# Dilated blocks on two alternating pairs of PSUM banks, and the second weight piece split ahead of rotation and substitution

## The chip, the cores and the metric

The kernel runs on one core of a Trainium2 chip. The metric is the time of one execution on the device, in microseconds, median of the runs. A profiled execution is one further run of the same program; its span goes from its first to its last instruction.

Five engines work side by side, each through its own queue in order: TensorE (PE: matmuls and transposes, PEld its weight loads), VectorE (DVE), ScalarE (ACT), GpSimd (POOL) and SyncE (SP), which here only issues the weight transfers. They wait for each other by semaphores. TensorE writes into PSUM, which has eight banks of 128 x 512 float32 words.

## The reference, cut to what matters

Two layers with 256 tokens and 1024 features. A layer normalizes its input, projects it with one wide matrix, and feeds the parts to three mixers: latent attention (A), gated DeltaNet (B) and dilated window attention (C). The change lies where C's projections and attention run, with B's triangular solve beside them.

```python
def hybrid_layer(x, ...):
    h = rms_norm(x, norm_g)
    proj = jnp.einsum('bsd,de->bse', h, w_in)
    (q_lat, kv_lat, z_a, dn_qkv, dn_a, dn_b, z_b, dil_qkv, z_c, gate_logits) = split_last(proj, IN_SPLITS)
    y_a = mla_branch(...)
    y_b = gated_deltanet_branch(...)   # per chunk of 64: triangular_solve(lower + eye, rhs)
    y_c = dilated_branch(...)          # three groups of heads: rms_norm and apply_rope on q and k, softmax, values
    ys = jnp.stack([y_a * silu(z_a), y_b * silu(z_b), y_c * silu(z_c)], axis=2)
    branch_out = jnp.einsum('bsnc,ncd->bsnd', ys, w_branch)
    mixed = jnp.sum(sigmoid(gate_logits) * branch_out, axis=2)
    return x + jnp.einsum('bsd,de->bse', mixed, w_out)
```

## The kernel before

**Units.** A layer's projections are cut into 60 units (`unit_list`). A unit multiplies half of the 1024 features (four chunks of 128) with 512 columns of weights, for both tiles of 128 tokens (t = 0 and 1). Two units, the halves of one product, accumulate into the same two PSUM banks, one for each t. The dilated branch has nine such blocks, `dil` 0 to 8, three for each of its groups g = 0, 1, 2: queries, keys, values.

| block | 0 | gate, branch | 1 | 2 | 3 | 4 | 5 | 6 | 7 | 8 | gate 1 |
|---|---|---|---|---|---|---|---|---|---|---|---|
| units | 16, 17 | 18 to 20 | 21, 22 | 23, 24 | 25, 26 | 27, 28 | 29, 30 | 31, 32 | 33, 34 | 35, 36 | 37, 38 |

All of these blocks use banks 0 and 1 (`unit_bank`, L256). At a block's first unit TensorE waits for each bank to be free, that is, for the eviction of the block before. ScalarE evicts: for queries and keys four squares with a sum (L1196) and one scaled copy into a staging buffer (L1199), for each t; for values the copy alone. Banks 2 and 3 are used in this part by steps of the DeltaNet: `dn_row` and `dn_kk` behind unit 22, `dn_X` behind unit 36, `dn_TX` behind unit 37.

**Weights.** To keep float32 accuracy each weight is used as a high and a low part, with three matmuls for a chunk (L787 to L789). A unit's weights come in two pieces, p = 0 and 1. SyncE loads a piece into one of four `raw` slots, once VectorE has split the piece four earlier (L708). ScalarE writes its high part (`w_hi`, L1130), and VectorE subtracts that from it (`w_lo`, L1464) in the step `prep`. `w_hi` and `w_lo` have five slots, so the split of a piece also waits until TensorE has used the piece five earlier. The pieces of unit u + 2 are split during unit u.

**Order.** `build_order` writes out one list of steps, and every engine runs through that list and does its own part of each step. Behind the matmuls of unit u stand: the split of piece 0 of unit u + 2; the eviction, where a block ends; the steps that `step_table` puts at u; the split of piece 1 of unit u + 2. Where the steps at u hold the marker `("ahead",)`, piece 1 is split at the marker instead of at the end. Only the first marker of a unit counts; units 24 and 41 have one.

```python
order += ahead(layer, u, 0)
if whole(u) or UNITS[u][2] == 1:
    order.append((layer, evict_step(u)))
cut = steps[u].index(("ahead",)) if ("ahead",) in steps[u] else len(steps[u])
order += [(layer, s) for s in steps[u][:cut]]
order += ahead(layer, u, 1)
order += [(layer, s) for s in steps[u][cut + 1:]]
```

**The steps beside the blocks**, with the engine of each part:

- `d_rope`: rotation of a group's queries or keys (VectorE, L1818 to L1823, four instructions); it waits for the eviction and reads the staging buffer. The next eviction of queries or keys waits for it.
- `d_rs` (GpSimd, L1937 and L1946): roots of the sums of squares. `d_scale` (GpSimd, L2098, two instructions): scaling by them, behind `d_rope`.
- `tr`: transposes (TensorE, L874), copied out by ScalarE (L1380). `sc`: scores (TensorE, L888 and L895), taken over by VectorE with the mask (L1771). `soft`: maximum (VectorE, L1779 to L1785), then four exponentials (ScalarE, L1399).
- `pT`: transposes of the probabilities (TensorE, L904), copied by ScalarE (L1380). `pv`: their product with the values (TensorE, L922 and L927), copied by ScalarE (L1389).
- `dn_S` 0 to 7, behind units 27 to 34: substitution, VectorE alone, in many small instructions (L1660 to L1666). `dn_T`, behind unit 35, ends it with a copy and two transposes (L1670 to L1672). Behind it wait ScalarE (`dn_wide`, four copies, L1313, standing ahead of its split of piece 1 of unit 37 and of the eviction of block 8) and TensorE (`dn_X`, L996, behind unit 36).

The functions that the diff touches follow.

Of the kernel before, what the change touches and what calls it, by code (L numbers as in the profile page):

```python
# [49 lines left out]
SOLVE_FIRST, SOLVE_UNITS = 27, 8  # L50
# [4 lines left out]
APART = (1, 2)  # L55
# [18 lines left out]
def unit_list():  # L74

    def halves(what, i, n):
        return [(what, i, hf, KC // 2, n) for hf in range(2)]

    def merged(n, c):

        return (halves("z", n, W) if c == 0 else []) + halves("gate", 2 * n + c, 512) + [("branch", 2 * n + c, 0, W // P, 512)]

    us = halves("latkv", 0, KV_RANK + ROPE) + halves("latq", 0, Q_RANK + 2 * H) + halves("dn", 0, W)
    us += [("qb", j, 0, Q_RANK // P, 2 * QK) for j in range(2)] + halves("dn", 1, W)
    us += [("kvb", j, 0, KV_RANK // P, 4 * HD) for j in range(2)] + halves("dn", 2, W)
    dil = [halves("dil", i, W) for i in range(3 * GROUPS)]

    us += merged(A, 0)[:2] + dil[0] + merged(A, 0)[2:]
    for d in dil[1:]:
        us += d  # L90
    us += merged(A, 1)
    for n in (C, B):
        us += merged(n, 0) + merged(n, 1)
    return us + halves("out", 0, 512) + halves("out", 1, 512)


UNITS = unit_list()
# [24 lines left out]
def step_table():  # L122

    st = {u: [] for u in range(NU)}

    def put(u, *steps):
        st[u] += steps

    put(3, ("m_tables",))
    put(2, ("dn_ea",), ("rstd_row",))  # L130
    put(4, ("lat_norm",))
    put(5, ("kpe",))
    put(7, ("dn_cv", 0, 0))
    put(8, ("dn_cv", 0, 1), ("q_sq", 0), ("q_sq", 1), ("q_rs",))
    put(9, ("q_rope", 0), ("q_rope", 1), ("tr", "mqn", 0), ("tr", "mqn", 1))
    put(3, ("dn_g0",), ("dn_g1",))

    put(11, ("tr", "mkp", 0), ("dn_th", 0), ("dn_silu", 0))
    put(12, ("k_sq", 0), ("k_sq", 1), ("k_rs",), ("dn_gc",), ("dn_cv", 1, 0))
    put(13, ("k_norm",))  # L140
    put(14, ("tr", "mkn", 0), ("tr", "mkn", 1), ("dn_cv", 1, 1), ("dn_bT", 0, 0), ("dn_bT", 0, 1), ("dn_ss", 0))
    put(15, *scores("m", 0), *scores("m", 1))
    put(16, ("pT", "m", 0, 0), ("dn_th", 1), ("dn_silu", 1))
    put(17, ("pT", "m", 1, 0), ("pv", "m", 0, 0), ("dn_cv", 2, 0))
    put(18, ("pv", "m", 1, 1), ("dn_bT", 1, 0), ("dn_bT", 1, 1), ("dn_ss", 1), ("m_out",), ("d_tables",))
    put(19, ("dn_bE", 1, 0))
    put(20, ("dn_bE", 1, 1))
    put(21, ("dn_cv", 2, 1))
    put(22, ("dn_th", 2), ("dn_silu", 2))
    put(23, ("dn_decay",), ("dn_bT", 2, 0), ("dn_bT", 2, 1))  # L150
    put(24, ("ahead",), ("dn_kkE",), ("dn_Uc",), ("dn_qkE",), ("dn_G",))
    put(36, ("dn_X",))
    put(37, ("dn_kd",), ("dn_TX",))
    put(38, ("dn_u", 0), ("dn_u", 1), ("dn_w",))
    put(40, ("dn_ds", 0))
    put(41, ("dn_ws", 1), ("dn_dec", 1))
    put(42, ("dn_ds", 1))
    put(43, ("dn_ws", 2), ("dn_dec", 2))
    put(44, ("dn_ds", 2))
    put(45, ("dn_ws", 3))  # L160
    put(46, ("dn_oc", 0), ("dn_oc", 1), ("dn_o", 0), ("dn_o", 1))
    put(47, ("dn_oss", 0), ("dn_oss", 1), ("dn_on",))
    for g in range(GROUPS):
        b = 20 + 6 * g
        put(b, ("d_rs", g, 0), ("d_rope", g, 0), *([("d_scale", g, 0)] if g in APART else []))
        put(b + 2, ("tr", "dq", 2 * g), ("tr", "dq", 2 * g + 1), ("d_rs", g, 1), ("d_rope", g, 1),
            ("d_scale", g, 1), *([("dn_row",), ("dn_kk",), ("dn_qk",)] if g == 0 else []))
        put(b + 4, ("tr", "dk", 2 * g), ("tr", "dk", 2 * g + 1))
        put(b + 5, *scores(g, 0))
        put(b + 6, *scores(g, 1))  # L170
        put(b + 6, ("pT", g, 0, 0))
        put(b + 7, ("pv", g, 0, 0), ("pT", g, 1, 0))
        if g in APART:
            put(b + 8, ("pv", g, 1, 0))
        else:
            put(b + 8, ("pv", g, 1, 0), ("pT", g, 1, 1))
            put(b + 9, ("pv", g, 1, 1))
    put(25, ("dn_H",))
    for n in range(SOLVE_UNITS):
        put(SOLVE_FIRST + n, ("dn_S", n))  # L180
    put(SOLVE_FIRST + SOLVE_UNITS, ("dn_T",), ("dn_wide",))
    put(39, ("d_c0",), ("d_c1",), ("d_first",))
    put(40, ("d_sum",))
    put(41, ("d_add",), ("ahead",), ("d_out",))
    put(49, ("b_out",))
    put(50, ("yT", B, 0), ("yT", B, 1))
    put(54, ("mT", 0), ("mT", 1))
    return st
# [12 lines left out]
def scores(a, t):  # L201
    return [("sc", a, t, j) for j in range(last_part(a, t) + 1)] + [("soft", a, t)]
# [18 lines left out]
def build_order():  # L221

    steps, middle = step_table(), middle_table()
    order = [(0, ("prep", 0, 0)), (0, ("xT", 0)), (0, ("prep", 0, 1)), (0, ("xT", 1)), (0, ("prep", 1, 0)), (0, ("prep", 1, 1)),
             (0, ("xT", 2)), (0, ("xT", 3)), (0, ("norm",))]

    def ahead(layer, u, p):

        q = piece_at(layer, u, p) + SPLIT - 1
        return [(q // (PIECES * NU), ("prep", q // PIECES % NU, q % PIECES))] if q < PIECES_ALL else []  # L230

    for layer in range(DEPTH):
        for u in range(NU):
            order.append((layer, ("unit", u, 0)))
            if u == 0 and layer > 0:
                order += [(layer, ("xT", 2)), (layer, ("xT", 3)), (layer, ("norm",))]
            order += [(layer, s) for s in middle.get(u, [])]
            order.append((layer, ("unit", u, 1)))
# [7 lines that stand above are left out]
            if u == NU - 2 and layer + 1 < DEPTH:  # L246
                order += [(layer + 1, ("xT", 0)), (layer + 1, ("xT", 1))]
    return order
# [4 lines left out]

def unit_bank(u, t):

    return t + {("latq", 0): 2, ("qb", 0): 2, ("dn", 1): 2, ("kvb", 1): 4, ("dn", 2): 2}.get(UNITS[u][:2], 0)  # L256


def banks(step):

    k, *a = step
    if k == "unit":
        return [unit_bank(*a)] if UNITS[a[0]][2] == 0 else []
# [122 lines left out]
def hybrid_trunk(nc, x, positions, norm_g, w_in, mla_q_a_norm_g, mla_w_q_b, mla_kv_a_norm_g, mla_w_kv_b,  # L386
                 mla_q_norm_g, mla_k_norm_g, dn_conv_w, dn_a_log, dn_dt_bias, dn_out_norm_g,
                 dil_q_norm_g, dil_k_norm_g, w_branch, w_out, tables, out):
    with ExitStack() as ctx:
# [352 lines left out]
        def _(pe):  # L742
            mm, tr = nc.tensor.matmul, nc.tensor.transpose

            def unit(step, layer):
# [12 lines left out]
                if starts:  # L758
                    pe.wait_ge(*free(step, layer))
                tok = slice(t, S, NT) if by_parity(u) else slice(t * P, (t + 1) * P)  # L760
                b = unit_bank(u, t)
                o = ps[b][:, 0:n]

# [345 lines left out]
        def _(act):  # L1109
# [22 lines left out]
            def evict(step, layer):  # L1132
# [30 lines left out]
                for t in range(NT):  # L1163
                    if what == "dil" and i % 3 == 2 and t == 0:
                        if i > 2:
                            act.wait_ge(*full(("pv", i // 3 - 1, 1, 0), layer))
                        else:

                            act.wait_ge(*full(("pv", "m", 1, 0), layer))
                            act.wait_ge(*after("vector", ("m_out",), layer))  # L1170
                    act.wait_ge(*full(bank_unit(u, t), layer))
                    b = unit_bank(u, t)
                    o = ps[b][:, 0:n]
                    if what == "latq":
# [966 lines left out]
```

## Time and profile before

| | |
|---|---|
| median of 3 runs | 783.84 us (783.74 to 783.97) |
| profiled execution | 783.82 us, span 782.0 us |
| busy, share of the span | PE 762.4 us (97%), PEld 656.6 (84%), DVE 584.7 (75%), ACT 476.6 (61%), POOL 175.2 (22%) |
| granted clock of TensorE | 1.00 |
| weights loaded | 122.06 MB, 157 GB/s over the span |
| chain that ended last | PE 81%, DVE 9%, ACT 7% |

In the rows below, a line of the timeline gives the start, the duration, the engine, the line of the kernel and the operation, output <- inputs, the shape, and how many instructions it merges (x2). A bracket at its end tells how long the engine had been idle before and what released it. `w_lo<-raw,w_hi` is a low half of weights, `at` the attention's buffers, `dn` the DeltaNet's. Of two merged instructions the second starts before the record of the first has ended, so the pair is shorter than twice one.

### The profile page before, as it was taken

The page shows a single profiled execution, that of the slowest core. Times are in us where ns is not written, and L with a number is a line of the kernel's source. Part 1 is how long each engine was busy: PE and PEld are TensorE (multiplying, and loading weights), DVE is VectorE, ACT ScalarE, POOL GpSimd, SP SyncE. Part 2 cuts the span into 40 slices and gives each one's busy share as a digit, 9 for nine tenths or more (in the row PEclk, how much of TensorE's full clock was granted, in tenths as well). Part 3 has the DMA queues.
Part 4 walks back from the last instruction along what each step waited for, and adds up shares of the span by engine and source line. Part 5 has one row for each costly group of instructions (what it writes and reads, how often), then busy time and mean ns, then how long its engine had stood idle before and what let it go on. Part 6 is the DMA issues. An engine that isn't in the chain of part 4 may idle for free.

```text
span 782.0 us, 12175 instructions
## 1 busy us (share of the span) xinstructions
PE 762.4 (97%) x4506; PEld 656.6 (84%) x4506; DVE 584.7 (75%) x846; ACT 476.6 (61%) x1073; POOL 175.2 (22%) x187
## 2 busy tenths in 40 slices
PE   7999999999999999999999999999999899999998
PEld 6999888878877888888899998888788778888886
DVE  6687878989887486776656886888997855958763
ACT  6869476678584654354457776765866576443451
POOL 1255105205031002411023511231222200116100
PEclk9999999999999999999999999999999999999999
DMA  8656544553645345455565563555345443555551
GB/s 244 209 191 200 160 143 131 155 164 108 196 156 162 105 138 189 135 188 173 150 197 181 162 192 106 177 159 165 113 156 164 136 158 96 182 185 160 171 182 54
DMA packets 73041, 124.97 MB, mean 160 GB/s; under 512 B 9757, under 2 KB 17047, under 8 KB 72983
## 3 DMA queue, kind: packets, MB, share of 16 engines
q1 hardware_dynamic: 72560, 124.13, 50.7%
q8 instruction: 36, 0.59, 0.3%
q14 instruction: 22, 0.18, 0.1%
q10 hardware_dynamic: 423, 0.06, 0.0%
HBM read 122.06 MB, written 1.05 MB: 157 GB/s over the span
## 4 chain that ended last, share of the span: by engine, by line
PE 81%; DVE 9%; ACT 7%; issue 2%; DMA 1%; SPq 0%; ACTq 0%; DVEq 0%
PE bank L787 20%; PE bank L789 20%; PE bank L788 20%; PE bank L769 3%; PE bank L771 3%; PE bank L770 3%; ACT w_hi L1130 2%; DVE w_lo L1464 2%; ACT at L1196 2%; PE bank L817 1%; ACT at L1399 1%; ACT at L1199 1%; DVE dn L1664 1%; DVE gate L1818 1%; PE bank L927 1%
## 5 line engine op out<-in xcount | busy, mean ns | idle before, releaser
L1464 DVE TENSOR_TENSOR w_lo<-raw,w_hi 128x1024 fp32r<-128x1024 f32 (+4 forms) x240 | 288.8, 1234 | 81.3 <-ACT w_hi L1130 78.5
L787 PE MATMUL bank<-w_hi,hT 128*128 128x512 f32 (+2 forms) x704 | 278.5, 396 | 11.8 <-DVE w_lo L1464 5.4
L1130 ACT ACTIVATE w_hi<-raw 128x1024 fp32r<-128x1024 f32 (+4 forms) x239 | 235.0, 1018 | 84.7 <-PE bank L789 73.3
L789 PE MATMUL bank<-w_hi,hT 128*128 128x512 f32 (+2 forms) x704 | 270.9, 385 | 0.0
L788 PE MATMUL bank<-w_lo,hT 128*128 128x512 f32 (+2 forms) x704 | 270.7, 385 | 0.0
L787 PEld LDWEIGHTS bank<-w_hi,hT 128*128 128x128 f32 x704 | 132.8, 189 | 41.9 <-DVE w_lo L1464 9.9
L789 PEld LDWEIGHTS bank<-w_hi,hT 128*128 128x128 f32 x704 | 132.7, 188 | 25.7
L788 PEld LDWEIGHTS bank<-w_lo,hT 128*128 128x128 f32 x704 | 133.0, 189 | 22.6
L1937 POOL TENSOR_TENSOR sm<-sm,tab 128x8 f32<-128x8 f32 (+3 forms) x46 | 62.7, 1362 | 218.8 <-ACT dn L1344 78.7
L769 PE MATMUL bank<-hT,w_hi 128*128 128x256 f32 x192 | 54.9, 286 | 0.0
L771 PE MATMUL bank<-hT,w_lo 128*128 128x256 f32 x192 | 54.3, 283 | 0.0
L770 PE MATMUL bank<-hT,w_hi 128*128 128x256 f32 x192 | 54.3, 283 | 0.0
L787 PE MATMUL bank<-w_hi,yT 128*128 128x512 f32 (+1 forms) x136 | 52.6, 387 | 0.0
L1399 ACT ACTIVATE at<-at,sm 128x128 f32<-128x128 f32 (+1 forms) x64 | 29.6, 464 | 37.0 <-DVE sm L1780 21.9
L789 PE MATMUL bank<-w_hi,yT 128*128 128x512 f32 (+1 forms) x136 | 51.7, 380 | 0.0
L788 PE MATMUL bank<-w_lo,yT 128*128 128x512 f32 (+1 forms) x136 | 51.7, 380 | 0.0
L1199 ACT ACTIVATE at<-bank,sm 128x512 f32<-128x512 f32 (+2 forms) x60 | 38.6, 654 | 16.3 <-PE bank L789 15.4
L1380 ACT COPY at<-bank 128x512 f32<-128x512 f32 x52 | 28.5, 588 | 21.5 <-PE bank L874 18.8
L1196 ACT ACTIVATE at<-bank,sm 128x128 f32<-128x128 f32 x96 | 33.8, 363 | 11.2 <-PE bank L789 6.4
L770 PEld LDWEIGHTS bank<-hT,w_hi 128*128 128x128 f32 x192 | 36.7, 191 | 0.0
L771 PEld LDWEIGHTS bank<-hT,w_lo 128*128 128x128 f32 x192 | 36.7, 191 | 0.0
L769 PEld LDWEIGHTS bank<-hT,w_hi 128*128 128x128 f32 x192 | 36.7, 191 | 0.0
(228 smaller groups left out, 966.6 us busy)
## 6 DMA issues: line engine op xcount, KB each, us to landing
raw<-in_w_in SPq DMA_DIRECT2D x168, 512.0 KB, 4.3
raw<-in_w_branch SPq DMA_DIRECT2D x24, 512.0 KB, 4.4
raw<-in_w_out SPq DMA_DIRECT2D x16, 512.0 KB, 4.3
raw<-in_w_in SPq DMA_DIRECT2D x8, 384.0 KB, 5.5
raw<-in_w_in SPq DMA_DIRECT2D x8, 320.0 KB, 4.2
raw<-in_mla_w_kv_b SPq DMA_DIRECT2D x8, 256.0 KB, 2.9
raw<-in_mla_w_q_b SPq DMA_DIRECT2D x4, 384.0 KB, 3.5
xs<-in_x SPq DMA_DIRECT2D x2, 512.0 KB, 5.1
```

The costliest lines, as they stand in the source:

```text
L769: mm(o, hi[:, k, c], src[0][:, a, :], start=first and f == 0, stop=False, skip_group_check=True)
L770: mm(o, hi[:, k, c], src[1][:, a, :], start=False, stop=False, skip_group_check=True)
L771: ins = mm(o, lo[:, k, c], src[0][:, a, :], start=False, stop=last, skip_group_check=True)
L787: mm(o, src[0][:, a, tok], hi[:, k, :], start=starts and p == k == 0, stop=False)
L788: mm(o, src[0][:, a, tok], lo[:, k, :], start=False, stop=False)
L789: last = mm(o, src[1][:, a, tok], hi[:, k, :], start=False, stop=ends(u, p) and k == k1 - k0 - 1)
L1130: av(view(w_hi, q % SPLIT, k1 - k0, n), view(raw, q % RAW, k1 - k0, n), ACT.Copy).then_inc(hi_done, 1)
L1196: ins = av(dst[:, c], o[:, c], ACT.Square, scale=scale, accum_out=d_part[d_slot(i)][:, t, h:h + 1])
L1199: ins = av(dst, o, func, scale=scale)
L1399: last = av(s, s, ACT.Exp, bias=nmx[:, n, t, h:h + 1], scale=scale, accum_out=den[:, n, t, h:h + 1])
L1464: tt(view(w_lo, q % SPLIT, k1 - k0, n), view(raw, q % RAW, k1 - k0, n), view(w_hi, q % SPLIT, k1 - k0, n).bitcast(F32), ALU.subtract).then ...
L1937: return tt(dst, src, c.broadcast_to(list(src.shape)), op)
```

## The change

It has two parts, both in how the order and the banks are written; no instruction is added or taken away.

1. `unit_bank` puts the blocks 3, 5 and 7 on banks 2 and 3. The blocks 0, 1, 2, 4, 6 and 8 stay on banks 0 and 1.
2. The marker `("ahead",)` is put in front of `d_rs` and `d_rope` in units 20, 22, 26, 28, 32 and 34, and in front of `dn_S` in units 27 to 34. In these units piece 1 of unit u + 2 is split before those steps and not behind them, but still behind the scores, softmax steps, transposes and `pv` of the same unit. In units 28, 32 and 34 two markers meet, and the second is a step that no engine has a part of.

```diff
@@ -162,8 +162,8 @@
     put(47, ("dn_oss", 0), ("dn_oss", 1), ("dn_on",))
     for g in range(GROUPS):
         b = 20 + 6 * g
-        put(b, ("d_rs", g, 0), ("d_rope", g, 0), *([("d_scale", g, 0)] if g in APART else []))
-        put(b + 2, ("tr", "dq", 2 * g), ("tr", "dq", 2 * g + 1), ("d_rs", g, 1), ("d_rope", g, 1),
+        put(b, ("ahead",), ("d_rs", g, 0), ("d_rope", g, 0), *([("d_scale", g, 0)] if g in APART else []))
+        put(b + 2, ("tr", "dq", 2 * g), ("tr", "dq", 2 * g + 1), ("ahead",), ("d_rs", g, 1), ("d_rope", g, 1),
             ("d_scale", g, 1), *([("dn_row",), ("dn_kk",), ("dn_qk",)] if g == 0 else []))
@@ -177,7 +177,7 @@
     put(25, ("dn_H",))
     for n in range(SOLVE_UNITS):
-        put(SOLVE_FIRST + n, ("dn_S", n))
+        put(SOLVE_FIRST + n, ("ahead",), ("dn_S", n))
     put(SOLVE_FIRST + SOLVE_UNITS, ("dn_T",), ("dn_wide",))
@@ -253,7 +253,7 @@
 def unit_bank(u, t):
 
-    return t + {("latq", 0): 2, ("qb", 0): 2, ("dn", 1): 2, ("kvb", 1): 4, ("dn", 2): 2}.get(UNITS[u][:2], 0)
+    return t + {("latq", 0): 2, ("qb", 0): 2, ("dn", 1): 2, ("kvb", 1): 4, ("dn", 2): 2, ("dil", 3): 2, ("dil", 5): 2, ("dil", 7): 2}.get(UNITS[u][:2], 0)
```

## Rows read from the trace of the kernel before

**Rows 1.** The page: busy us, share and instructions of each engine.

```profile
PE 762.4 (97%) x4506; PEld 656.6 (84%) x4506; DVE 584.7 (75%) x846; ACT 476.6 (61%) x1073; POOL 175.2 (22%) x187
```

**Rows 2.** Waits of TensorE, whole span: us in total, times, longest.

```profile
PE bank L787 <- DVE w_lo L1464: 5.4, 6, 1.7
PE bank L787 <- ACT at L1199: 4.8, 6, 1.1
```

**Rows 3.** Timeline of TensorE: the waits in units 27 to 36.

```profile
172.20 0.50 PE L787 MATMUL bank<-w_hi,hT 128*128 128x512 f32 x1 [1.14 <-ACT at L1199]
...
195.08 0.51 PE L787 MATMUL bank<-w_hi,hT 128*128 128x512 f32 x1 [0.24 <-DVE w_lo L1464]
...
214.21 0.50 PE L787 MATMUL bank<-w_hi,hT 128*128 128x512 f32 x1 [0.61 <-ACT at L1199]
...
224.31 0.50 PE L787 MATMUL bank<-w_hi,hT 128*128 128x512 f32 x1 [1.64 <-DVE w_lo L1464]
...
238.30 0.51 PE L787 MATMUL bank<-w_hi,hT 128*128 128x512 f32 x1 [0.84 <-DVE w_lo L1464]
```

**Rows 4.** The chain of waits, 236.9 to 245.6: start, us, what.

```profile
240.29 0.46 DVE dn L1672
...
242.44 2.00 ACT w_hi L1130 x2
...
245.07 0.50 PE bank L787
```

**Rows 5.** Waits of VectorE, 163.3 to 239.3: us in total, times, longest.

```profile
DVE gate L1818 <- ACT at L1199: 4.1, 4, 1.7
DVE w_lo L1464 <- ACT w_hi L1130: 2.1, 2, 1.3
DVE at L1771 <- PE bank L888: 2.1, 1, 2.1
```

**Rows 6.** Timelines of VectorE and TensorE as unit 25's second half starts.

```profile
158.77 0.68 DVE L1631 TENSOR_TENSOR dn<-bank,dn 128x512 f32<-128x512 f32 x1
...
159.38 0.39 PE L787 MATMUL bank<-w_hi,hT 128*128 128x512 f32 x1
```

**Rows 7.** Timeline of VectorE: splits, first rotation instruction, two substitution instructions.

```profile
149.42 3.19 DVE L1464 TENSOR_TENSOR w_lo<-raw,w_hi 128x1024 fp32r<-128x1024 f32 x2
...
174.37 1.23 DVE L1818 TENSOR_TENSOR gate<-at 128x1024 f32<-128x1024 f32 x1 [0.16 <-ACT at L1199]
...
178.16 2.36 DVE L1464 TENSOR_TENSOR w_lo<-raw,w_hi 128x1024 fp32r<-128x1024 f32 x2
180.44 1.00 DVE L1660 SCALAR_TENSOR_TENSOR dn<-dn 128x1 f32<-128x1 f32 x1
...
182.94 0.22 DVE L1660 SCALAR_TENSOR_TENSOR dn<-dn 128x1 f32<-128x1 f32 x1
...
211.22 2.36 DVE L1464 TENSOR_TENSOR w_lo<-raw,w_hi 128x1024 fp32r<-128x1024 f32 x2 [0.82 <-ACT w_hi L1130]
```

**Rows 8.** Timeline of ScalarE: high halves, an eviction, the exponentials of two softmax steps.

```profile
177.07 2.01 ACT L1130 ACTIVATE w_hi<-raw 128x1024 fp32r<-128x1024 f32 x2
...
182.12 0.37 ACT L1196 ACTIVATE at<-bank,sm 128x128 f32<-128x128 f32 x1 [0.18 <-issue]
...
188.34 2.04 ACT L1130 ACTIVATE w_hi<-raw 128x1024 fp32r<-128x1024 f32 x2
...
208.50 0.40 ACT L1399 ACTIVATE at<-at,sm 128x128 f32<-128x128 f32 x1 [5.34 <-DVE sm L1780]
...
210.06 2.00 ACT L1130 ACTIVATE w_hi<-raw 128x1024 fp32r<-128x1024 f32 x2
...
216.17 0.39 ACT L1399 ACTIVATE at<-at,sm 128x128 f32<-128x128 f32 x1
...
218.18 2.01 ACT L1130 ACTIVATE w_hi<-raw 128x1024 fp32r<-128x1024 f32 x2
```

**Rows 9.** Timeline of GpSimd: one `d_scale`.

```profile
179.64 2.78 POOL L2098 TENSOR_TENSOR gate<-gate,sm 128x512 f32<-128x512 f32 x2
```

## The prediction

> **What bounds the kernel now.** I read the busy line first: TensorE is busy for 762 of 782 us [rows 1], so at most 20 us are to be had, and only where it idles. Next came its list of waits: 10.2 us are twelve waits of L787, six for a low half of the weights (`w_lo`, L1464) and six for an eviction (L1199) [rows 2]. Their times show six in each layer, all over the dilated blocks, units 25 to 37, and the same to 0.1 us. So everything below is worked out on layer 0 (times from the start of the span) and doubled.
>
> The timeline then gives each wait its place [rows 3]. Unit 27 starts at 172.20, 1.14 us late, because banks 0 and 1 still hold block 3; unit 33 at 214.21, 0.61 late, for block 6. The second pieces of units 30, 34 and 36 are late by 0.24, 1.64 and 0.84. The sixth wait, at 245.07, is the start of unit 37.
>
> That last one decides the case, and the chain of waits shows what it hangs on [rows 4]: VectorE's `dn_T`, the end of substitution, until 240.29 + 0.46, some 240.74, ScalarE's four `dn_wide` copies, two high halves at 242.44, the eviction of block 8, and only then unit 37, 4.33 us behind the end of `dn_T`. TensorE is there before it has to be. Whatever is won between units 25 and 36 is given back at unit 37, unless `dn_T` ends earlier too. So the quantity to forecast is when VectorE reaches `dn_T`.
>
> In the 76 us before that `dn_T` VectorE waits for only 8.3: 2.1 for high halves, 4.1 before rotations (L1818, for the eviction), 2.1 for TensorE's scores [rows 5]. That is an engine with little slack, whose work overlaps ScalarE's.
>
> **The change, part by part.** *Banks.* No instruction is added; blocks 3, 5 and 7 fill banks 2 and 3. Units 27 and 33 find their banks free, and TensorE regains 1.14 + 0.61 us and about 0.2 for each refill (the first matmul behind a wait takes 0.50 us [rows 3]), 2.2 us a layer. Unit 37 stays on banks 0 and 1 behind block 8. One wait is new: bank 3 was last used by `dn_kk`, whose eviction L1631 ends at 158.77 + 0.68 = 159.45, while unit 25's second half starts at 159.38 [rows 6]. It costs between nothing and 0.3 us there; I take 0.1. Only TensorE's own queue stands behind it and the later chain hides it. Banks 2 and 3 are next wanted by `dn_X` in unit 36, long after block 7's eviction, at no cost. The leftover second marker in units 28, 32 and 34 emits nothing on any engine, and no engine but VectorE changes its order: ScalarE has no part in `d_rs`, `d_rope`, `d_scale` or `dn_S`, and GpSimd and SyncE keep their queues.
>
> *Second pieces ahead.* TensorE's three waits for `w_lo` (0.24 + 1.64 + 0.84, with refills 3.3 us) may go, as a subtraction of 1.14 us (half of 2.28, from 178.16 to 180.44 [rows 7]) no longer stands behind 3.8 us of rotation (174.37 to 178.16) or 2 to 3.4 us of substitution. But the subtraction needs ScalarE's high half, and ScalarE makes that behind its softmax, evictions and copies, whose order is unchanged. VectorE's queue is in order: it now stands still where it rotated or substituted before. The work itself stays the same, so the shift of `dn_T` is the difference in idle time. New idle times, in order:
>
> - Unit 26. VectorE ends its softmax part at 174.21 (rotation started at 174.37 after 0.16 idle [rows 7]). ScalarE has four exponentials and a copy first and starts the high half at 177.07 [rows 8], so the subtraction starts at 178.16 as before, but the rotation has not run meanwhile. Idle 3.95.
> - Unit 28. Rotation now runs from 179.3 to 183.1, and ScalarE's eviction of block 4 needs it done (the staging buffer): it starts at 183.1 instead of 182.12 [rows 8]. Of that, 0.44 us disappear between its halves, where it waited for TensorE, so the high half starts at 188.34 + 0.4 to 0.6, and VectorE can subtract from about 189.8. It is free at 189.0: 179.3 + 3.6 (rotation, 187.13 to 190.76 the next time) + three subtractions 3.4 + substitution 1.84 + 0.83 lost to GpSimd. Idle 0.76.
> - Unit 31. Old: softmax part ends at 208.47, substitution for 2.0 us, 0.82 idle, subtraction at 211.22. Now there is nothing before the subtraction: 211.22 - 208.47 = 2.75 (exponentials from 208.50, high half [rows 7, 8]).
> - Unit 32. Exponentials at 216.17, copy, high half at 218.18: 2.01, and 1.16 from its start to the subtraction's (210.06 to 211.22): idle 3.2 [rows 7, 8].
> - Unit 34 has none: ScalarE's high half ends 1 us before VectorE asks.
> - The 1.31 of unit 27's second piece stays (TensorE, ScalarE and VectorE come there as before).
>
> Sum 11.97. The old 8.30 was the same 1.31 and 6.99 that now vanish, being covered by the later VectorE. Difference +3.67. Against it stands contention: the first two substitution instructions took 1.00 and 1.08 us where the next of the first kind takes 0.22, because GpSimd was in `d_scale` from 179.64 [rows 7, 9]: 1.57. Now a subtraction meets it, for 0.83 (two of them took 3.19 us instead of 2.36 at 149.42, beside another `d_scale` [rows 7]). That is -0.74, and +3.67 - 0.74 = +2.9; adding the instructions up one by one gives +2.7. I take +2.8. The bounds are +2.0 (unit 28's idle hidden, unit 32's shorter by 0.2) and +3.8 (contention as before, or on both subtractions). If the first subtraction is held for longer, unit 28's idle shrinks by as much, since ScalarE sets that start.
>
> The Trainium skill (SBUF — State Buffer, SBUF: two separate sides) says that VectorE with two SBUF inputs and GpSimd lock one port pair for a whole instruction. By it the subtraction would be held for up to one of `d_scale`'s two instructions, which changes the sum by less than 0.6 us.
>
> *Then, at unit 37.* `dn_T` ends at 240.74 + 2.8 = 243.5, unit 37 starts at 245.07 + 2.8 = 247.9. TensorE, with its waits gone, would be through unit 36 at about 241.2 (old 242.7; it also waits some 0.6 us before `pv` of unit 27, 1.7 before that of unit 33 and 1.2 before unit 35, for a copy or a split that is now late) and stands still for 2.3 us before `dn_X` and 2.9 before unit 37. Past unit 37 all queues keep their order and TensorE is the bound again, so nothing is given back: +2.8 a layer, +5.6 in all. Profiled execution 783.82 (span 782.0); the median of the runs is 783.84, so the sum holds for both: 783.8 + 5.6 = 789.4.
>
> **The rivals.** *A: the gain reaches the end.* If VectorE's new idle time up to `dn_T` is below the old 8.3 us, `dn_T` ends before 240.74 and unit 37 with it. With `dn_T` out of the way all five waits are won: 2.2 + 3.3 = 5.5 us a layer, 11.0 in all, 772.8. For it: TensorE's waits do name exactly the two things the change removes. Against it: the chain behind 245.07 [rows 4], and three idle times of 3 us that follow from ScalarE's own rows. 12 in 100, with in-between outcomes (775 to 782) another 6.
>
> The Trainium skill (Perfetto Trace Analysis, Optimizing Tensor Performance) advises to rotate independent groups of matmuls through different banks so that evacuation overlaps the next group. Its own part of this is the 2.2 us a layer above, a kernel of 779.4, if nothing else were bound; the chain speaks against it.
>
> *B: nothing moves.* If VectorE's lost overlap is made up (substitution and rotation shorter when GpSimd is elsewhere, the idle times half as long), `dn_T` ends within 0.7 us of 240.74, unit 37 starts as before, and the bank part shows as fewer waits and the same time: 783.8. 8 in 100.
>
> *C: more than the chain.* If the late splits also delay the landing of weights (a raw slot is refilled only behind its split), high halves come later still, and each of the four idle times grows by about 1 us: +4 more a layer, up to 797. The walk leaves the landings at least 1 us to spare at nearly all pieces, so 6 in 100.
>
> **How the numbers follow.** Forecast (slower, by +2.0 to +3.8 a layer, 787.8 to 791.4): 68 in 100. A and its in-betweens 18, B 8, C 6. 0.2% is 1.6 us (782.3 to 785.4), about what a measurement of this kernel can tell from no change. Faster 0.18; same 0.08; slower 0.74. The range holds the forecast, B and the nearer half of C: 783 to 794.
>
> **What would show it.** Right: unit 37 starts near 247.9 and 4.3 us behind `dn_T`; a new wait of some 2 us at `dn_X` (L996) released by L1672; `w_lo` waiting for `w_hi` in this stretch about 10 us instead of 2; L1818 no longer waiting for L1199; TensorE's waits for L1199 down from three to one. Wrong: `dn_T` ending before 240.7, or a chain behind unit 37 that does not pass through it. The forecast fails if ScalarE reaches its high halves earlier than now, as nothing in the order lets it.

## The result and the profile after

| | before | changed |
|---|---|---|
| median | 783.90 us (783.74 to 784.10, 4 runs) | 792.70 us (792.34 to 793.54, 4 runs) |
| ratio, 95% interval | 1 | 1.0116 (1.0104 to 1.0128) |
| profiled execution (span) | 783.82 us (782.0) | 793.54 us (791.7) |
| granted clock of TensorE, mean | 1.00 | 0.991 |

The change makes the kernel 8.8 us slower. 789.4 was forecast, with a range of 783 to 794.

TensorE's waits in the changed kernel (us in total, times, longest), to be held against [rows 2]:

```profile
PE bank L787 <- ACT at L1199: 5.1, 2, 2.6
PE bank L996 <- DVE dn L1672: 3.9, 2, 2.0
...
PE bank L874 <- POOL gate L2098: 2.9, 2, 1.5
PE bank L787 <- DVE w_lo L1464: 2.6, 3, 0.9
...
PE bank L927 <- ACT at L1380: 1.4, 2, 0.7
```

Of the twelve waits of before only that of unit 37 is left in each layer, four times as long, and five others have come. The timeline of TensorE gives them their places in layer 0, from unit 27 (`pv`) over unit 28's transposes and unit 35 to `dn_X` and unit 37; it answers to [rows 3] and to the last line of [rows 4].

```profile
177.81 1.16 PE L927 MATMUL bank<-at 128*128 128x128 f32 x8 [0.70 <-ACT at L1380]
...
187.64 1.09 PE L874 MATMUL bank<-tab,gate 128*128 128x128 f32 x8 [1.45 <-POOL gate L2098]
...
230.66 0.47 PE L787 MATMUL bank<-w_hi,hT 128*128 128x512 f32 x1 [0.94 <-DVE w_lo L1464]
...
244.06 0.69 PE L996 MATMUL bank<-dn 32*32 32x32 f32 x32 [1.97 <-DVE dn L1672]
244.69 1.10 PE L874 MATMUL bank<-tab,gate 128*128 128x128 f32 x8
248.34 0.80 PE L787 MATMUL bank<-w_hi,hT 128*128 128x512 f32 x1 [2.56 <-ACT at L1199]
```

TensorE gets through unit 36 earlier than before and then stands still twice, 1.97 and 2.56 us, for the end of substitution. The chain of waits between 236 and 252 (start, us, what) is that of [rows 4], later:

```profile
243.56 0.46 DVE dn L1672
...
246.67 1.04 ACT w_hi L1130
247.71 0.58 ACT at L1199
248.30 0.04 issue
248.34 0.80 PE bank L787
```

`dn_T` ends at 244.02, 4.32 us ahead of unit 37; before these were 240.74 and 4.33. Part of the 3.28 us is older than this stretch: the transpose L1642 (`dn_G`, behind unit 24) starts 0.57 us later, at 161.74 and not 161.17. That is scatter: in the traces of the experiments it starts anywhere from 160.7 to 161.6. From that transpose to the end of `dn_T` it is 82.28 us against 79.57 before, +2.7; in layer 1 also +2.7.

VectorE's timeline, in which the waits stand that make the difference ([rows 7] is its counterpart), with the rotation now behind the split:

```profile
178.75 1.23 DVE L1464 TENSOR_TENSOR w_lo<-raw,w_hi 128x1024 fp32r<-128x1024 f32 x1 [3.95 <-ACT w_hi L1130]
179.89 1.22 DVE L1818 TENSOR_TENSOR gate<-at 128x1024 f32<-128x1024 f32 x1
...
212.41 1.22 DVE L1464 TENSOR_TENSOR w_lo<-raw,w_hi 128x1024 fp32r<-128x1024 f32 x1 [2.67 <-ACT w_hi L1130]
...
221.52 1.23 DVE L1464 TENSOR_TENSOR w_lo<-raw,w_hi 128x1024 fp32r<-128x1024 f32 x1 [3.15 <-ACT w_hi L1130]
```

Its waits from 163.3 to 242.6, the counterpart of [rows 5], are one kind only:

```profile
DVE w_lo L1464 <- ACT w_hi L1130: 11.1, 4, 3.9
```

Then there is a loss that the forecast has not. The stretch from the start of unit 37 to the wait at L1483 is the same work in both kernels. It lasted 25.67 us before (245.07 to 270.74) and 27.69 after (248.34 to 276.03). The view by stretches (length, busy us and count of PE, PEld, DVE, ACT, POOL, then the granted clock, DMA share, GB/s) shows it in the first 6.7 us, first of the changed kernel, then of before:

```profile
248.30:255.00 6.70, 6.66 (x20) 5.34 (x21) 4.07 (x5) 5.26 (x8) 0.00 (x0) 0.67 0.72 227
```

```profile
245.00:251.80 6.80, 6.73 (x59) 5.41 (x60) 4.38 (x6) 5.30 (x9) 0.00 (x0) 1.00 0.77 236
```

The granted clock fell to its lower level (1.2 of 2.4 GHz). By the same view it was 0.99 from 244 to 246, behind the first standstill, and 0.50 from 246 to 248, within the second. The timeline has the first ten matmuls of unit 37 about 0.43 us apart and the next ones 0.23, which makes the 2.0 us:

```profile
249.79 0.63 PE L787 MATMUL bank<-w_hi,hT 128*128 128x512 f32 x1
250.22 0.63 PE L788 MATMUL bank<-w_lo,hT 128*128 128x512 f32 x1
...
253.25 0.39 PE L787 MATMUL bank<-w_hi,hT 128*128 128x512 f32 x1
253.48 0.39 PE L788 MATMUL bank<-w_lo,hT 128*128 128x512 f32 x1
```

The account of the profiled execution (9.7 us of span): 0.6 at the start, 2.7 and 2.7 by the chain, 2.0 and 2.2 by the clock in the two layers, less 0.4 regained between the layers, whose place I did not trace.

### The profile page after: what moved, and what is told of

The parts are those of the page before. It is cut to its first block, busy times and chain, and to the rows that moved or that the text cites. A ratio compares the mean times of both kernels' runs of the same rounds, so it can differ in the third digit from the quotient of the medians.

```text
span 791.7 us, 12175 instructions
## 1 busy us (share of the span) xinstructions
PE 765.9 (97%) x4506; PEld 660.1 (83%) x4506; DVE 584.5 (74%) x846; ACT 476.2 (60%) x1073; POOL 172.1 (22%) x187
## 4 chain that ended last, share of the span: by engine, by line
PE 74%; DVE 13%; ACT 7%; issue 4%; DMA 1%; POOL 1%; SPq 0%; ACTq 0%; POOLq 0%
PE bank L787 18%; PE bank L789 18%; PE bank L788 18%; DVE w_lo L1464 4%; PE bank L769 3%; PE bank L771 3%; PE bank L770 3%; ACT w_hi L1130 2%; ACT at L1399 2%; PE bank L817 1%; DVE gate L1818 1%; DVE at L1819 1%; DMA raw<-in_w_in 1%; ACT at L1196 1%; PE bank L874 1%
## 5 line engine op out<-in xcount | busy, mean ns | idle before, releaser
L787 PE MATMUL bank<-w_hi,hT 128*128 128x512 f32 (+2 forms) x704 | 279.6, 397 | 9.3 <-ACT at L1199 5.1
L788 PE MATMUL bank<-w_lo,hT 128*128 128x512 f32 (+2 forms) x704 | 272.2, 387 | 0.0
L787 PEld LDWEIGHTS bank<-w_hi,hT 128*128 128x128 f32 x704 | 133.9, 190 | 36.3 <-ACT at L1199 5.6
L788 PEld LDWEIGHTS bank<-w_lo,hT 128*128 128x128 f32 x704 | 134.2, 191 | 23.3
L1937 POOL TENSOR_TENSOR sm<-sm,tab 128x8 f32<-128x8 f32 (+3 forms) x46 | 55.9, 1216 | 208.4 <-ACT dn L1344 78.7
L787 PE MATMUL bank<-w_hi,yT 128*128 128x512 f32 (+1 forms) x136 | 52.6, 387 | 0.0
L788 PE MATMUL bank<-w_lo,yT 128*128 128x512 f32 (+1 forms) x136 | 51.7, 380 | 0.0
L1199 ACT ACTIVATE at<-bank,sm 128x512 f32<-128x512 f32 (+2 forms) x60 | 38.6, 656 | 11.1 <-PE bank L789 10.1
L2098 POOL TENSOR_TENSOR gate<-gate,sm 128x512 f32<-128x512 f32 x20 | 25.1, 1275 | 57.1 <-DVE gate L1823 57.1
L770 PEld LDWEIGHTS bank<-hT,w_hi 128*128 128x128 f32 x192 | 36.7, 191 | 0.0
```

The lines of the kernel that those rows point to most:

```text
L770: mm(o, hi[:, k, c], src[1][:, a, :], start=False, stop=False, skip_group_check=True)
L787: mm(o, src[0][:, a, tok], hi[:, k, :], start=starts and p == k == 0, stop=False)
L788: mm(o, src[0][:, a, tok], lo[:, k, :], start=False, stop=False)
L1199: ins = av(dst, o, func, scale=scale)
L1937: return tt(dst, src, c.broadcast_to(list(src.shape)), op)
```

## The experiments

All times are medians beside runs of the kernel before on the same chip (783.8 to 783.9).

| kernel | us | ratio (95%) | clock in the profile |
|---|---|---|---|
| e1: banks alone | 786.15 | 1.0023 (1.0014 to 1.0032) | 0.996 |
| e2: splits ahead alone | 793.33 | 1.0117 (1.0103 to 1.0131) | 0.991 |
| e3: changed, waits filled | 788.40 | 1.0058 (1.0045 to 1.0072) | 0.998 |
| e4: banks, splits ahead of substitution only | 784.02 | 1.0001 (0.9992 to 1.0010) | 0.993 |
| e5: e4, waits filled | 779.42 | 0.9942 (0.9928 to 0.9957) | 1.000 |
| e6: e4, `dn_wide` behind unit 37 | 774.12 | 0.9873 (0.9857 to 0.9890) | 1.000 |
| e7: e4, split ahead of rotation in unit 26 | 787.11 | 1.0039 (1.0024 to 1.0054) | 0.993 |
| e8: before, `dn_wide` behind unit 37 | 781.88 | 0.9974 (0.9963 to 0.9984) | 1.000 |
| e9: changed, `dn_wide` behind unit 37 | 785.02 | 1.0011 (1.0001 to 1.0020) | 0.995 |
| e10: e6, `dn_X` and what follows a unit later | 772.57 | 0.9856 (0.9842 to 0.9869) | 1.000 |
| e11: e4, split ahead of substitution in unit 31 too | 785.66 | 1.0017 (1.0008 to 1.0026) | 0.991 |
| e12: e6 without the banks | 775.29 | 0.9889 (0.9875 to 0.9902) | 1.000 |

### Each part alone: e1 and e2

e1 is the kernel before with the third hunk of the diff, e2 with the first two.

> The banks alone: blocks 3, 5 and 7 on banks 2 and 3, all splits where they were before. Theory (the end of substitution sets unit 37): TensorE's waits for L1199 at units 27 and 33 go, 2.2 us a layer, and come back in front of dn_X and unit 37; dn_T ends near 240.7 and unit 37 starts 4.3 us later, near 245.1, as before. Time 783.9, within 0.8. Rival A (the gain reaches the end): 783.9 - 4.4 = 779.5. Rival clock: if the longer standstill ahead of unit 37 already lowers TensorE's clock, unit 37 is some 2 us slower in each layer, up to 787.9.

> The splits ahead alone: all blocks on banks 0 and 1 as before, the markers as in the changed kernel. Theory: VectorE's idle time before dn_T is what it is in the changed kernel (11.1 us where w_lo waits for w_hi), dn_T ends near 243.5 to 244, unit 37 starts near 248, so the whole loss is there: 792.7, within 1.0. Rival (both parts are needed for the loss, as the banks let TensorE run ahead): about half of it, 788. Rival (waits for banks add up with it): 797.

e2 has the whole loss, 793.3: the two parts do not need each other for it. Its waits at units 27 and 33 are still there, and `dn_X` waits 1.96 and unit 37 2.56 us as in the changed kernel.

e1 gains nothing (it loses 2.3 us), but not by the way I had put on record. TensorE's timeline:

```profile
177.47 1.16 PE L927 MATMUL bank<-at 128*128 128x128 f32 x8 [0.66 <-ACT at L1380]
...
224.06 0.50 PE L787 MATMUL bank<-w_hi,hT 128*128 128x512 f32 x1 [2.49 <-DVE w_lo L1464]
...
246.44 0.50 PE L787 MATMUL bank<-w_hi,hT 128*128 128x512 f32 x1 [0.68 <-ACT at L1199]
```

The 2.2 us are given back before the chain's end already, 0.66 at the `pv` behind unit 27 and the rest in unit 34: the split there is VectorE's and comes at about the same time as before (224.06 against 224.31), so the wait for it grows from 1.64 to 2.49. Behind that longer wait the clock falls:

```profile
224.00:227.00 3.00, 2.94 (x8) 2.35 (x9) 2.79 (x9) 0.52 (x3) 0.00 (x0) 0.63 0.61 175
```

Two of the eleven executions had a mean clock of 0.998 and took 783.9 and 784.1 us; the others, at 0.993 to 0.996, took 785.9 to 786.5. So with hardly a fall of the clock e1 is what was expected, 784, and the rest is the rival that I had for the clock, in another place. It also reaches the end in another way. Unit 37 itself runs at full clock here (25.64 us to the wait at L1483). But TensorE, slower in unit 34, ends block 7 later, and VectorE's next rotation waits for its eviction, 3.33 us instead of 1.72:

```profile
232.41 1.25 DVE L1818 TENSOR_TENSOR gate<-at 128x1024 f32<-128x1024 f32 x1 [3.33 <-ACT at L1199]
```

From L1642 to the end of `dn_T` it is 80.7 us, against 79.6 before, in both layers: these 1.1 us, twice, are the 2.3 us of e1. A lower clock of TensorE was paid for through VectorE's chain.

### The clock: e3, e5

```diff
+            def keep_busy(b, n):
+                for _ in range(n):
+                    mm(ps[b][:, 256:256 + TAB_FIRST], ident, tab[:, 0:TAB_FIRST], start=True, stop=True)
             def dn_X(step, layer):
+                pe.wait_ge(*free(step, layer))
+                keep_busy(b, FILL_X)
                 pe.wait_ge(*after("vector", ("dn_T",), layer))
...
+                if (what, i) == ("dk", 2 * GROUPS - 1):
+                    pe.wait_ge(*free(("dn_TX",), layer))
+                    keep_busy(banks(("dn_TX",))[0], FILL_U)
```

with `FILL_X, FILL_U` = 3, 5 in e3 (on the changed kernel) and 1, 5 in e5 (on e4, below).

> The changed kernel with matmuls of no use while TensorE would stand still: three of 239 columns before dn_X waits for dn_T, five before unit 37 (into free columns of banks 2 and 3). Nothing else waits for them. Theory (of the loss of 8.8 us, 5 to 5.5 are the later dn_T and the rest is TensorE at 1.2 GHz behind the two waits, unit 37 to the wait at mixed L1483 lasting 27.69 us instead of 25.67): granted clock 1.00 in the second half of the span's stretch at unit 37, 792.7 - 4.0 = 788.7. Rival (the clock is not the cause, unit 37 is slow for its operands): 792.7 or more.

```profile
241.40 1.37 PE L999 MATMUL bank<-tab 128*128 128x239 f32 x6
243.52 0.69 PE L1006 MATMUL bank<-dn 32*32 32x32 f32 x32 [0.74 <-DVE dn L1682]
...
245.07 2.18 PE L999 MATMUL bank<-tab 128*128 128x239 f32 x10
247.80 0.50 PE L788 MATMUL bank<-w_hi,hT 128*128 128x512 f32 x1 [0.54 <-ACT at L1209]
```

(L996, L1199 and L1672 are ten lines further down in this kernel, and L787 is L788.) The added matmuls (L999) are of no use, they stand where TensorE would wait anyway (for its banks they wait as the next step would), and unit 37 starts as late as ever, 4.3 us behind `dn_T`. But from 247.8 the granted clock is 1.00, and the kernel takes 788.4: 4.3 us less. The 0.998 of its profile is a lower clock in the first 20 us of the span, not at unit 37. The remaining 4.5 us over before are the chain's. This is the cleanest split of the loss: half chain, half clock.

### Splits ahead of substitution only: e4, e5

```diff
-        put(SOLVE_FIRST + n, ("dn_S", n))
+        put(SOLVE_FIRST + n, *([("ahead",)] if n != 4 else []), ("dn_S", n))
```

and the banks; `d_rope` keeps its place ahead of the split.

> Banks as changed, but the second piece is split ahead only of dn_S (units 27 to 30 and 32 to 34), behind d_rope where both stand, and not in unit 31, where a softmax part precedes. Theory: by the time VectorE comes to these splits the high half is there, so its idle time stays at about 8 us or less and dn_T ends at 240.7 or up to 1 us earlier; TensorE's five waits between units 25 and 36 go and it stands still for some 6 us ahead of unit 37 instead. Without a change of clock 783.9 or up to 2 less; with the clock falling as in the changed kernel 787.9. Rival A: 772.9.

> The kernel e4_banks_solve with matmuls of no use in TensorE's two waits: one of 239 columns before dn_X waits for dn_T, five before unit 37. Theory (e4's time hides a gain of its chain, dn_T ending at 238.4 instead of 240.7, behind 10 us at 1.2 GHz): granted clock 1.00 from unit 37 on, 784.0 - 4.1 = 779.9, within 0.8. Rival (the lower clock costs nothing, as TensorE waits anyway): 784.

e4: all of TensorE's waits for splits are gone, `dn_T` ends 77.5 us behind L1642's start, 2.1 less than before (up to 1 was expected), and the time is 784.0, no change. e4's timeline of TensorE has the reason, standstills at the same two places, the first shorter (some 6 us in all were expected, 3.2 came):

```profile
238.46 0.69 PE L996 MATMUL bank<-dn 32*32 32x32 f32 x32 [0.61 <-DVE dn L1672]
...
242.74 0.80 PE L787 MATMUL bank<-w_hi,hT 128*128 128x512 f32 x1 [2.56 <-ACT at L1199]
```

and from 242.7 to 249.5 a granted clock of 0.57. With the waits filled (e5) it takes 779.4, at a clock of 1.00 in all executions: 4.4 less than before, about twice the 2.1 of the chain. A shorter chain had been hidden behind a lower clock.

### Which places cost: e7, e11

```diff
 # e7
-        put(b, ("d_rs", g, 0), ("d_rope", g, 0), ...
+        put(b, *([("ahead",)] if g == 1 else []), ("d_rs", g, 0), ("d_rope", g, 0), ...
 # e11
-        put(SOLVE_FIRST + n, *([("ahead",)] if n != 4 else []), ("dn_S", n))
+        put(SOLVE_FIRST + n, ("ahead",), ("dn_S", n))
```

> The kernel e4_banks_solve with one marker more, ahead of the rotation in unit 26, the place with the longest new idle time of VectorE (3.95 us) in the changed kernel. Theory (each such split makes VectorE stand still while ScalarE does its softmax, and dn_T is later by most of it): 3.95 of idle there, less up to 1.8 of later waits that it covers, dn_T later by 2.2 to 3, time 788.5 to 790. Rival (one such place is absorbed by the slack behind it): 784.

> The kernel e4_banks_solve with the marker ahead of dn_S in unit 31 too, the second place where a split stands behind a softmax step. Theory: VectorE idles 2.7 us there instead of 0.8, the substitution is 1.9 later, and of that the wait of 1.27 before the next rotation covers a part: dn_T later by 0.8 (from 0.6 to 1.9), 785.6 (785.2 to 787.8). Rival (absorbed): 784.

Each has one line in VectorE's timeline, e7's first and then e11's:

```profile
178.33 1.23 DVE L1464 TENSOR_TENSOR w_lo<-raw,w_hi 128x1024 fp32r<-128x1024 f32 x1 [3.94 <-ACT w_hi L1130]
```

```profile
210.61 1.23 DVE L1464 TENSOR_TENSOR w_lo<-raw,w_hi 128x1024 fp32r<-128x1024 f32 x1 [2.67 <-ACT w_hi L1130]
```

The idle time is that of the changed kernel to 0.01 us in both. From L1642 to the end of `dn_T` e7 needs 79.4 us and e11 78.1, against e4's 77.5: 3.94 us of idle cost 1.9, and 2.67 instead of 0.8 cost 0.6. The slack behind takes the rest. My 2.2 to 3 for e7 was too high: more of the later waits were swallowed than I had counted (e4's of 0.15, 0.50, 0.41, 0.79 and 0.20 us are all gone in e7, 2.05 together), and 787.1 lies below the 788.5 that I gave. e11's 785.7 is what was expected, but its ten executions fall in two groups, four at a clock of 0.996 (783.7 to 784.4) and six at 0.991 (785.5 to 786.2), so the times alone do not part chain from clock there; the timeline does.

### ScalarE's queue behind `dn_T`: e6, e8, e9

```diff
-    put(SOLVE_FIRST + SOLVE_UNITS, ("dn_T",), ("dn_wide",))
+    put(SOLVE_FIRST + SOLVE_UNITS, ("dn_T",))
...
-    put(37, ("dn_kd",), ("dn_TX",))
+    put(37, ("dn_wide",), ("dn_kd",), ("dn_TX",))
```

> The kernel e4_banks_solve with dn_wide put behind unit 37, so that ScalarE's two high halves and the eviction of block 8 no longer stand behind dn_T. Theory (unit 37 is held by ScalarE's queue behind dn_T, 4.3 us): the wait of 2.6 us before unit 37 goes, the clock stays at 1.00 for want of a long standstill, unit 37 starts at 239.9 to 240.3 instead of 242.74: 784.0 - 2 x 2.7 - 4.1 = 774.5, within 1.5. Rival (another work of the same unit is next late, the split of unit 37 or the eviction): 779 to 781.

> The kernel before with dn_wide put behind unit 37 and nothing else. Theory (unit 37 is held only by ScalarE's queue behind dn_T): the wait of 0.65 us before unit 37 goes with its refill, unit 37 starts at 244.1 instead of 245.07 and nothing behind it changes: 783.9 - 2 x 1.0 = 781.9, within 0.6. Rival (the chain to unit 37 has a second strand of the same length, the eviction of block 8 or its high halves): 783.9.

> The changed kernel with dn_wide put behind unit 37. Theory: dn_T still ends at about 243.4 to 244 and TensorE still waits 2 us before dn_X, but unit 37 follows the transposes at about 245.5 instead of 248.3 and the clock stays up: 792.7 - 2 x 2.8 - 4 = 783.1, within 1.5. Rival (dn_T holds unit 37 by another way than ScalarE's queue): 792.

e8 took 781.9 as expected: the wait before unit 37 is gone and unit 37 starts at 244.07. e6 took 774.1: with the chain cut, the waits that e4 had removed count at last. e9 took 785.0, 7.7 less than the changed kernel but 1.9 more than expected. Its `dn_X` still waits,

```profile
242.96 0.85 PE L996 MATMUL bank<-dn 32*32 32x32 f32 x32 [1.95 <-DVE dn L1672]
```

and that one standstill is enough to lower the clock in most executions: the ten go from 782.8 at 1.000 to 785.8 at 0.995.

### What is left, and the banks' own worth: e10, e12

e10 also moves `dn_X`, `dn_TX` with `dn_kd`, and `dn_u` with `dn_w` from units 36, 37, 38 to 37, 38, 39. e12 is e6 with all blocks on banks 0 and 1.

> The kernel e6_wide_later with dn_X, dn_TX and dn_u with dn_w each one unit later (37, 38, 39). Theory: the wait of 0.6 us before dn_X in each layer goes with its refill, and the chain of the states from unit 40 on still has time: 774.1 - 1.5 = 772.6, within 0.7. Rival (dn_u and dn_w now stand just before dn_ds in unit 40, whose waits take the place of the one removed): 774 or more.

> The kernel e6_wide_later without the banks: all blocks on banks 0 and 1. It tells what the banks are worth once dn_T does not hold unit 37. Theory: TensorE waits again for evictions at units 27 and 33 (1.4 and 0.9 us with refills) and no longer 0.65 before pv of unit 27 and 0.6 before dn_X: 1.0 us more in a layer, 776.1, within 0.8. Rival A's rule (the whole 2.2 us a layer): 778.5. Rival (the banks are worth nothing even then): 774.1.

e10 is the fastest of all, 772.6, 1.4% below before. It exchanges two waits, at `dn_X` and at L1483, for one of 0.76 before a `pv` (L922) behind the copies of `dn_w`. In e12 TensorE waits at the old places,

```profile
172.65 0.50 PE L787 MATMUL bank<-w_hi,hT 128*128 128x512 f32 x1 [1.14 <-ACT at L1199]
...
214.13 0.50 PE L787 MATMUL bank<-w_hi,hT 128*128 128x512 f32 x1 [0.60 <-ACT at L1199]
```

yet it is only 1.2 us slower than e6: the banks are worth 0.6 us a layer, not 2.2. In their place e6 has a wait of 0.65 before the `pv` behind unit 27 and one of 0.62 before `dn_X`, which e12 has not.

## Why the prediction was right, and what it left out

- **The bound.** That unit 37 is held by `dn_T` through ScalarE's queue [rows 4] is shown: 4.33, 4.32, 4.3 us behind it in before, changed and e3, and no longer when `dn_wide` is moved (e6, e8).
- **The idle times of VectorE.** Forecast 3.95, 0.76, 2.75 and 3.2 us in units 26, 28, 31 and 32; measured 3.95, none, 2.67 and 3.15. Ahead of unit 28's both the two subtractions (3.20 us instead of 2.36) and the first substitution instruction (0.99 instead of 0.22) met `d_scale`, which itself grew from 2.78 to 3.87 us. The step that said that ScalarE sets that start and contention and idle time trade off held: VectorE's rotation there starts at 191.55, where the forecast of 190.9 with the 0.57 of the earlier shift gives 191.5.
- **The shift of `dn_T`.** Forecast +2.8 us a layer, measured +2.7 in both. Its two terms were not that good. The idle time grew by 2.8 (8.3 to 11.1) and not by 3.67, and contention changed by nothing (0.84 + 0.77 now, some 1.6 before) and not by -0.74. The two misses cancel, which is the trade of the step before and not luck, but the sum as written had both terms wrong.
- **The number.** 792.7 lies above the 787.8 to 791.4 of the forecast itself. It lies in the range of 783 to 794 only because that was held open upwards for C, which did not come true: that part is luck.
- **The signs.** L1818 no longer waits for L1199, `w_lo` waits 11.1 us for `w_hi` (about 10 forecast), `dn_X` waits 1.97 (2.3), unit 37 waits 2.56 (2.9). The waits before the two `pv` were 0.70 and 0.22 (0.6 and 1.7), before unit 35 0.94 (1.2). That of 1.45 before unit 28's transposes, for `d_scale`, was not in the text. The new wait for bank 3 in unit 25 is there, 0.13 us (0.36 between two matmuls instead of 0.23), 0.1 forecast. None of them matters for the end, since `dn_T` is later than all.
- **Rivals A and B** fell with `dn_T`; C's late landings did come, at two pieces: ScalarE waits 0.67 us at 204.2 and 1.70 us at 234.8 for a weight piece, where it waited for none before. But VectorE came to both later still, and its idle times are no longer than forecast, so they cost nothing.
- **The step that failed** is the last one, "Past unit 37 all queues keep their order and TensorE is the bound again, so nothing is given back". It counted TensorE's standstills of 2.3 and 2.9 us only as time. The clock granted behind it cost another 2 us in each layer, 4.3 of the 8.8 by e3. The chain's own part was 4.5 (e3 against before) where the sum had 5.6: of the 1.1 between, 0.4 is what the layers regain between them and 0.2 the shift of 2.7 instead of 2.8; the rest is not settled, and e3's four executions differ by 0.9.
- **The banks' 2.2 us** a layer were right as a sum of waits and wrong as a worth: a loss in e1, 0.6 in e12 against e6.

By the Trainium skill (TensorE: Matmul & The Clock Gate, HAM oscillation — how this bites in real kernels) TensorE's clock falls when a gap between its matmuls is too long. The runs agree in kind. They add that one standstill of 2.49 us (e1) or 1.95 us (e9) was enough in most executions and not in all. Whether several short ones add up is not shown: the second one of the changed kernel, 2.56 us, is longer than these by itself.

## What to carry to other kernels

Before an operation is moved ahead in an engine's in-order queue, ask when its input is ready there: behind a softmax or eviction of another engine the move turns overlapped work into idle time, while ahead of work that starts after the input has come (e4) it is free. Follow a gain to the next point where another engine's chain arrives; in e4 five waits taken from each layer of TensorE were worth nothing, and with one step moved in ScalarE's queue (`dn_wide`) the same edit was worth 7.8 us (e6 against e8). And price a longer standstill of TensorE twice, as time and as the clock behind it.

## What the runs showed of the hardware that I had not expected

- The granted clock went to 1.2 GHz behind one standstill of 2.49 us (e1, in nine of eleven executions by their mean clocks), behind one of 1.95 (e9, in most; in the trace the clock is 0.65 in the microsecond behind it, 243 to 244), within the second of two of 1.97 and 2.56 with 1.7 us of small work between (changed), and of 0.61 and 2.56 (e4); behind 1.64 us (before) it stayed at 2.4 in nearly all. In the changed kernel ten matmuls of 512 columns then stood 0.43 us apart instead of 0.23.
- Matmuls into unused columns during the waits (1.4 and 2.2 us of them in e3, 0.6 and 2.2 in e5) kept it up, and were worth 4.3 and 4.6 us (e3, e5).
- VectorE and GpSimd hold each other up in both directions: with two subtractions and a substitution instruction against one `d_scale`, VectorE lost 0.84 + 0.77 us and `d_scale` took 3.87 us, where the next one took 2.07.
